# Expert gates of a two-layer diffusion trunk: the first dense block selected ahead of the sparse blocks, and the one-hot products begun earlier

**Profile.** How to read it: one execution, slowest core, us unless ns; L and a number is a source line. 1 busy time by engine, 2 the same in 40 slices (tenths; PEclk the granted TensorE clock), 3 DMA queues, 4 the chain that set the end, 5 groups by cost and what they waited for, 6 DMA issues and landing times. The chain is left out here.

```text
span 3983.3 us, 62295 instructions
## 1 busy us (share of the span) xinstructions
PE 3695.1 (93%) x20734; PEld 3225.4 (81%) x20734; DVE 3179.5 (80%) x5860; ACT 2007.1 (50%) x3715; POOL 1215.7 (31%) x969
## 2 busy tenths in 40 slices
PE   7997988999999899999998999788899999899998
PEld 4886867888888778888886777567899999899997
DVE  4997889997876588888885777758988776788887
ACT  3123235888888622222225455433488888333333
POOL 1332213333333244444432222123133222233331
PEclk9998999999999999999999999889899999999999
DMA  5441137999999899999981222221689999999996
GB/s 218 164 155 67 53 96 244 339 350 353 348 346 345 304 408 385 385 386 387 381 343 59 91 80 92 68 85 64 205 305 336 344 357 337 356 372 374 374 373 234
DMA packets 422426, 1052.08 MB, mean 264 GB/s; under 512 B 37200, under 2 KB 181584, under 8 KB 417232
## 3 DMA queue, kind: packets, MB, share of 16 engines
q1 hardware_dynamic: 260944, 539.81, 38.8%
q0 software_dynamic: 119808, 436.26, 29.3%
q10 hardware_dynamic: 41472, 73.42, 5.0%
HBM read 933.97 MB, written 115.34 MB: 263 GB/s over the span
## 5 line engine op out<-in xcount | busy, mean ns | idle before, releaser
L143 ACT ACTIVATE w_hi<-w_raw 128x1024 fp32r<-128x1024 f32 x536 | 568.1, 1060 | 1154.4 <-PE psum L1442 827.4
L175 PE MATMUL psum<-h_hi,w_hi 128*128 128x512 f32 (+1 forms) x2208 | 857.0, 388 | 100.6 <-PEq L758 33.1
L176 PE MATMUL psum<-h_lo,w_hi 128*128 128x512 f32 (+1 forms) x2208 | 826.6, 374 | 0.0
L177 PE MATMUL psum<-h_hi,w_lo 128*128 128x512 f32 (+1 forms) x2208 | 824.0, 373 | 0.0
L154 DVE TENSOR_TENSOR w_lo<-w_raw,w_hi 128x1024 fp32r<-128x1024 f32 x424 | 519.3, 1225 | 337.3 <-ACT w_hi L143 314.3
L1440 PE MATMUL psum<-a_hie,w_hi 128*128 128x512 f32 (+1 forms) x2048 | 738.4, 361 | 44.6 <-DVE a_loe L1529 44.6
L1286 POOL DMA_INDIRECT u_rowsg<-in_peer_u_rows,expert_idx x416 | 453.9, 1091 | 1002.7 <-DVE u_rowsg L1017 872.8
L1441 PE MATMUL psum<-a_loe,w_hi 128*128 128x512 f32 (+1 forms) x2048 | 731.1, 357 | 0.0
L1442 PE MATMUL psum<-a_hie,w_lo 128*128 128x512 f32 (+1 forms) x2048 | 730.8, 357 | 0.0
L1421 POOL DMA_INDIRECT v_rowse<-in_peer_v,expert_idx x416 | 458.7, 1103 | 745.5 <-DVE row_sume L1538 732.6
L154 POOL TENSOR_TENSOR w_lo<-w_raw,w_hi 128x1024 fp32r<-128x1024 f32 x116 | 295.2, 2545 | 915.6 <-ACT w_hi L143 915.6
(11 more groups left out here) (287 smaller groups left out, 5513.1 us busy)
## 6 DMA issues: line engine op xcount, KB each, us to landing
w_raw<-in_peer_u SPq DMA_DIRECT2D x256, 512.0 KB, 5.6
w_raw<-in_peer_v SPq DMA_DIRECT2D x256, 512.0 KB, 6.0
gates<-stageg SPq DMA_DIRECT2D x108, 512.0 KB, 10.1
acts<-act_gg ACTq DMA_DIRECT2D x128, 256.0 KB, 5.5
gte<-gates SPq DMA_DIRECT2D x32, 1024.0 KB, 8.2
act_fe<-acts SPq DMA_DIRECT2D x128, 256.0 KB, 7.8
ada_rows<-in_ada_rows SPq DMA_DIRECT2D x48, 512.0 KB, 3.7
acts<-act_gg ACTq DMA_DIRECT2D x128, 176.0 KB, 5.3
```

Source lines behind the costliest of these rows:

```text
L143: act.activation(self.weights(s)[0], self.raw[:, slot, :], ACT.Copy).then_inc(self.hi_done, 1)
L175: pe.matmul(out, wh, hi[:, k], start=(k == 0), stop=False)
L176: pe.matmul(out, wh, lo[:, k], start=False, stop=False)
L177: last = pe.matmul(out, wl, hi[:, k], start=False, stop=(k == KC - 1))
```

**Timings so far.**

| what | value |
|---|---|
| median of 3 runs | 3984.05 us (3983.85 to 3984.91) |
| profiled execution | 3985.04 us, span 3983.3 us |
| busy share of the span | TensorE 93%, VectorE 80%, ScalarE 50%, GpSimd 31% |
| first and last one-hot product of the two stages | 649.3 us and 3383.1 us |
| last product of the chunks in layer 1 | starts at 3412.9 us |
| one position's three products, from start to start | 0.68 us in layer 0 (512 tokens), 0.48 to 0.50 us in layer 1 (352 tokens) |
| one group of one-hot products | 1.06 us |
| first dense selection handed to TensorE | 630.6 us in layer 0, 2883 us in layer 1 |

**Task.**

```python
def peer_ffn(h, w_q, keys, u_tab, v_tab):
    ...
    s_top, i_top = lax.top_k(s, PEER_TOPK)
    cand_s = (s_top[..., 0, :, None] + s_top[..., 1, None, :]).reshape(...)   # 16 x 16 sums for each head
    cand_i = (i_top[..., 0, :, None] * PEER_NKEYS + i_top[..., 1, None, :]).reshape(...)
    best_s, pos = lax.top_k(cand_s, PEER_TOPK)
    idx = jnp.take_along_axis(cand_i, pos, axis=-1)
    gates = jax.nn.softmax(best_s, axis=-1)
    ...
        pre = jnp.einsum('ced,cd->ce', jnp.take(u_tab, ii, axis=0), hh)
        act = jax.nn.gelu(pre.astype(jnp.float32), approximate=False).astype(hh.dtype)
        return jnp.einsum('ce,ced->cd', act * gg, jnp.take(v_tab, ii, axis=0))
```

**Patch.** The first dense block is selected first. The sparse blocks and the second dense block follow it, with evenly spaced ends; later dense blocks keep their place ahead of their own groups. The one-hot products begin after 11 chunks in layer 0 (16 before) and after 14 in layer 1 (22 before). With that the distance of two groups stays at 7 positions in layer 0 and goes from 9 to 10 in layer 1. The row dots begin 16 positions behind the end of the first sparse selection, as before, which now lies later.

```diff
-LEAD = (16, 22)
+LEAD = (11, 14)
...
-        order = [(lead * KC // 2, True, 0), (lead * KC - END_AT + 2, False, 0)]
-        for b in range(1, max(dense, S)):
-            order += [(start(b - 1) + P // 4 * gap // 3 * 2 // (2 if b < dense else 1), True, b)] if b < S else []
-            order += [(start(b) - END_AT, False, b)] if b < dense else []
+        order = [(lead * KC - END_AT + 2, False, 0)]
+        then = [(True, x) for x in range(S)] + [(False, 1)]
+        begin, end = order[0][0], start(1) - END_AT
+        order += [(begin + (end - begin) * (x + 1) // len(then), *what) for x, what in enumerate(then)]
+        order += [(start(b) - END_AT, False, b) for b in range(2, dense)]
+        DOTS_AT = order[1][0] + 16
 
         def dots_by(p):
 
-            p0 = lead * KC // 2 + 16
-            return max(0, min(dots, dots * (p - p0) // (END - 16 - p0)))
+            return max(0, min(dots, dots * (p - DOTS_AT) // (END - 16 - DOTS_AT)))
```

**Effect.** The kernel now needs 0.64% less time.

| | median | range |
|---|---|---|
| before | 3984.48 us (4 runs) | 3983.85 to 3984.91 |
| after | 3959.51 us (4 runs) | 3955.68 to 3961.05 |

The ratio is 0.9936 with a 95% interval from 0.9920 to 0.9952: about 25 us faster. The profiled execution of after took 3958.1 us (span 3956.4, before 3983.3).

A forecast was written before the change was run, and what follows sets the result against it. The prediction took TensorE to set the pace of both stages, losing time to late selections or a lagging ScalarE. Its terms, -9 + 10 - 13 + 8 - 9 = -13 us, gave 3971 us, range 3955 to 3987 us.

The forecast's parts named there:

- Layer 0, the first wait goes: -9: Layer 0's start: TensorE's 9.4 us wait for the first dense selection, behind two VectorE selections, goes: -9 us.
- Layer 0, three selections in 222 positions: +10: Layer 0, positions 66 to 288: VectorE must make three selections, comes about 15 to 20 us late (before about 6): +10 us.
- its other side: Layer 0: ScalarE waits in line for VectorE's selection steps, holds back gelu and accumulators; about 3995 us; chance of slower 0.11.
- Layer 1, the first wait goes: -13: Layer 1, before the first dense selection: TensorE's 8.8 us idle goes, -9, and some 4 behind it: -13 us.
- Layer 1, dense block 1 late: +8: Layer 1: dense block 1's selection now comes about 8 us late, by the same sum as in layer 0: +8 us.
- Layer 1, the wider spacing: -9: Later in layer 1: groups every 10 positions instead of 9 ease ScalarE's one-hot work; 9 of 15 to 20 us lost: -9.

**Why the time fell by 25 us, and where the prediction was off.**

**The main cause.** In the middle of layer 1 ScalarE sets the pace while groups of one-hot products stand 9 positions apart, and the change sets them 10 apart: put back to 9 in the changed kernel, it costs 15.2 of the 25 us. From 2990 to 3320 us of the kernel before, ScalarE shows these groups and waits (first the groups of its line view, then its waits):

```profile
L1207 ACT ACTIVATE ojg<-apartg,gate_Tg 128x128 f32<-128x128 bf16 x238 | 98.3, 481 | 0.0
L1197 ACT ACTIVATE apartg<-iota,gate_Tg 128x128 bf16<-128x128 f32 x240 | 76.7, 388 | 0.0
L143 ACT ACTIVATE w_hi<-w_raw 128x1024 fp32r<-128x1024 f32 x45 | 47.7, 1060 | 24.7 <-ACT act_gg L1184 22.6 <-PE psum L177 2.2
L1218 ACT ACTIVATE stageg<-psum 128x512 f32<-128x512 f32 x60 | 34.5, 575 | 0.0
```

```profile
ACT w_hi L143 <- ACT act_gg L1184: 22.6, 41, 0.8
ACT w_hig L143 <- ACT act_gg L1184: 10.8, 20, 0.5
```

Busy 292.2 us of 330 looks like 11% to spare. But of the 37.8 us that are left, 33.4 us are waits for its own gelu, in which it also issues the store of the result (0.54 us each time); 3.3 us are waits for TensorE. The engine is full. (TensorE's busy time in this stretch is 317.0 us, so it is close behind.) One chunk of it, in order of time (start, length, instruction, idle before it):

```profile
3039.76 1.06 ACT L143 ACTIVATE w_hi<-w_raw 128x1024 fp32r<-128x1024 f32 x1 [0.54 <-ACT act_gg L1184]
3040.73 1.26 ACT L1197 ACTIVATE apartg<-iota,gate_Tg 128x128 bf16<-128x128 f32 x4
3041.90 1.64 ACT L1207 ACTIVATE ojg<-apartg,gate_Tg 128x128 f32<-128x128 bf16 x4
3043.44 0.58 ACT L1218 ACTIVATE stageg<-psum 128x512 f32<-128x512 f32 x1
3043.92 0.45 ACT L1184 ACTIVATE act_gg<-psum 128x352 f32<-128x352 f32 x1
3044.47 0.34 ACTq L1187 DMA_DIRECT2D acts<-act_gg  x1
3044.91 1.06 ACT L143 ACTIVATE w_hig<-w_raw 128x1024 fp32r<-128x1024 f32 x1 [0.54 <-ACT act_gg L1184]
```

A chunk with one group takes ScalarE 5.15 us (3039.76 to 3044.91), of which the group is about 3.2; a chunk without groups takes TensorE 3.8 to 4.0, and a group 1.06 more. With 88 groups over 110 chunks instead of 99, ScalarE's work is the same, but 9 of the groups lie in chunks where it had time. Layer 1's stage went from 617.0 to 595.5 us. With the spacing alone put back to 9 in the changed kernel it took 614.4 us and the kernel 3974.7 instead of 3959.5. With half of ScalarE's Abs passes of layer 1 left out of the old kernel, nothing else touched, the stage took 589.9 us and the kernel 3957.4, and TensorE's idle time between chunks 48 and 112 fell from 13.0 to 0.3 us. So the load of ScalarE is the cause, not VectorE and not the alignment of the groups.

The pace alone overstates the gain. These are the windows from chunk 48 to chunk 112 of layer 1, before and after (stretch, busy time of TensorE, its weight loads, VectorE, ScalarE and GpSimd, granted clock, DMA):

```profile
3033.64:3349.44 315.80, 302.80 (x2002) 299.48 (x2001) 241.47 (x390) 279.63 (x648) 93.26 (x91) 0.99 0.99 342
```

```profile
3022.04:3321.00 298.96, 293.78 (x1944) 292.04 (x1943) 246.76 (x389) 260.06 (x594) 115.53 (x104) 1.00 1.02 381
```

The stretch is 16.8 us shorter. TensorE's idle time fell from 13.0 to 5.2 us; about 6.0 us are 5.7 groups of 1.06 us that now stand in other chunks, which is no gain; the rest is the same work taking TensorE less time.

The Trainium skill, "Perfetto Trace Analysis", section "Optimization Strategy", says that interleaving stretches with different most-contended engines may help. This case agrees: with the groups back at 9 apart, and so out of chunks that TensorE held, the stage of layer 1 took 18.9 us longer. The Trainium skill, on the same page, section "Identifying the Most-Contended Engine", takes the engine with the highest occupancy as the one to work on, and for TensorE goes by MFU and the share of the weight loads. By the weight loads that would be TensorE here (313.7 of 330 us, against 292.2 of ScalarE), and the run with fewer Abs passes decides for ScalarE.

**The order is what makes the spacing affordable.** The leads alone, with the sparse block still selected first, took 3989.8 us: TensorE waited 18.0 us in layer 0 and 25.3 us in layer 1 for two selections. The order alone, with the old leads, took 3989.5 us: the first waits vanished and came back at later selections. Neither half is faster than the 3984 us of before, and together they take 3959.5. The stages of the two layers show the same: 830.2 and 617.0 us before, 835.3 and 619.4 with the order alone, 843.0 and 612.2 with the leads alone, 827.0 and 595.5 with both. Groups 10 apart by a lead of 18 chunks in layer 1, with the old order, took 3979.9 us.

**The prediction, step by step.** It forecast 3971 us, 13 us faster, and the time came out at 3959.5, inside its range of 3955 to 3987. The gain is about twice the sum, and several terms were off by as much as they were worth; that the time lies in the range owes something to its width of 32 us.

- *Layer 0, the first wait goes: -9.* The direction is right, the size too small. The step priced the wait of 9.4 us alone. With the order alone, and the groups where they were, chunk 20 came 19.0 us earlier. Of these, 12.6 us are TensorE's idle time up to there, which fell to nothing (9.4 us and three smaller waits); about 1.4 us are the products right behind the wait, seven of which took 2.97 us instead of 1.59 at a granted clock of 0.50 and 0.69 (631 to 635 us). The remaining 5 us are not gained by TensorE: its trace has 560 matmuls from the first gelu to that of chunk 20 before and 539 with the order alone, and 21 at 0.23 us are 4.8 us. In the kernel before, ScalarE's gelu, held up by VectorE's selections, came later behind its products.
- *Layer 0, three selections in 222 positions: +10.* Right in cause and near in size: chunks 20 to 32 gave back 14.2 us, of which 7.8 us are idle time of TensorE (2.7 before, 10.5 after). The way is the one that the prediction kept for its other side, ScalarE in line for VectorE's selection (11.4 us). With the second sparse block of the changed kernel selected behind dense block 1 this wait vanished and the kernel took 3950.1 us.
- *The end of layer 0 was not priced.* The last group moved from position 1020 to 980, so the last stores of the gates left 11 us ahead of the last gelu and not 2 us ahead of it, and the first expert product waited 12.3 us behind that gelu instead of 15.6: -3.3. Layer 0 gave some 6 us, where the sum had +1.
- *Layer 1, the first wait goes: -13.* With the order alone, chunk 20 came 16.2 us earlier. In the changed kernel only 5.4 us are seen at chunk 28, since by then it has made 11 groups instead of 5; six groups are 6.4 us of TensorE, so the step is worth about 12 and was near.
- *Layer 1, dense block 1 late: +8.* This failed as a difference. From chunk 28 to 48 the changed kernel kept its lead (-5.4 to -6.0 us); the kernel before also had a slow stretch there, and the sum charged the new one only. TensorE's idle time in it was 5.8 us before and 7.1 after: +1.4 in place of +8.
- *Layer 1, the wider spacing: -9.* The mechanism was right and the size too small. With the spacing alone put back to 9 in the changed kernel, the stage took 18.9 us longer, some 5 us of them late weights behind the last group, so the step was worth 14 to 19 us. The step took half of TensorE's idle time that it saw; of the 13.0 us between chunks 48 and 112, 7.8 went, so for this stretch it was near; with the spacing put back, TensorE's idle time was also 4.4 us longer ahead of chunk 48, which the step left out. The pace could be sized from ScalarE's rows, though not the gain: 0.089 fewer groups in a chunk, at 3.2 us of ScalarE each (3040.73 to 3043.92 in the timeline above), is 0.28 us a chunk; measured were 0.26.

**What to carry to other kernels.**

A full engine need not show a busy share near 100%: add its short waits for its own results to its busy time (here 292.2 and 33.4 of 330 us), and if the sum fills the stretch, try that engine as the one that sets the pace, and work moved to a stretch where it idles. Count a gain over the whole stage, since a faster stretch may only hold less work. A wait for a serial step can cost more than its length (9.4 us here came with 3.2 us of smaller waits and 1.4 us at a lower clock), but moving the step later only helps if the next stretch has room for it. Two edits that each lose can win together: here the order freed the start for the earlier groups, and the earlier groups used it.

**What was not expected of the hardware.**

With groups set back to 9 apart in the changed kernel, weights arrived late in group-free chunks of layer 1, once they were used at one in 3.8 us (4.0 and 5.7 us of waiting at ScalarE). The DMA share is 0.99 to 1.02 from 2990 to 3320 us in the kernels before and after and in the one with fewer Abs passes. So transfers may be the next limit there; no run here tests it.
